# Rotary turns of the first projections as two fp32r passes over a high and a low part

### What does this kernel compute?

```python
def rotary(x, pos, rot_dim, base):
    half = rot_dim // 2
    inv = jnp.exp(-math.log(base) * jnp.arange(half, dtype=jnp.float32) * 2.0 / rot_dim)
    ang = pos.astype(jnp.float32)[..., None] * inv
    cos, sin = jnp.cos(ang)[:, :, None, :], jnp.sin(ang)[:, :, None, :]
    xf = x.astype(jnp.float32)
    x1, x2 = xf[..., :half], xf[..., half:rot_dim]
    out = jnp.concatenate([x1 * cos - x2 * sin, x1 * sin + x2 * cos, xf[..., rot_dim:]], axis=-1)
    return out.astype(x.dtype)
```

### What was edited?

In nsa, rq and rk, ScalarE makes a second, rounded copy of each rotary chunk (`ropehi`), VectorE subtracts it from the chunk in PSUM (`ropelo`), and a turn becomes two fp32r matmuls into the same bank with an fp32r copy of the permutation matrix. There are two slots of high and low parts, by the chunk's place in its block. A bank may be written again when the low part of its chunk is done. The second set of sine tables is made after nsa's last rotation, in place of before the first, and its sines are taken inside rq. The body of `trig_table` is that of the old loop.

```diff
@@ -207,6 +207,9 @@
         narrowT = rstd
         Pb = sb("Pb", [P, 2, S])
         posi = sb("posi", [P, S], I32, used[0])
+        ropehi = sb("ropehi", [P, 2, S], F32R, used[0] - 4 * KB)
+        ropelo = sb("ropelo", [P, 2, S], F32R, used[0])
+        permr = sb("permr", [P, 2 * P], F32R, R + 28 * KB)
         PT = sb("PT", [P, 2, S])
         SQ = [Pb[:, 0, :], Pb[:, 1, :], PT[:, 0, :], PT[:, 1, :]]
         selr = sb("selr", [P, 8], F32R)
@@ -260,6 +263,7 @@
         ada_landed = [sem(f"ada_landed{i}") for i in range(ADA_SLOTS)]
         mod_added, mod_turned, mod_summed = (sem(n) for n in ("mod_added", "mod_turned", "mod_summed"))
         trig_arg, trig_ready = sem("trig_arg"), sem("trig_ready")
+        rope_perm, rope_hi, rope_lo = sem("rope_perm"), sem("rope_hi"), sem("rope_lo")
         n_add, n_rcp, n_all = sem("n_add"), sem("n_rcp"), sem("n_all")
         lt_sq, lt_add, lt_sum, lt_root, lt_rcp, lt_all = (sem(n) for n in ("lt_sq", "lt_add", "lt_sum", "lt_root", "lt_rcp", "lt_all"))
         gf_sq, root_ready, dn_scaled = sem("gf_sq"), sem("root_ready"), sem("dn_scaled")
@@ -319,6 +323,20 @@
                         n_ms[name, v] = len(MS_EVENT)
                         MS_EVENT[len(MS_EVENT)] = post_event[name, kind, v]
         post_ms = lambda name, v: n_ms[name, v]
+        TWO_PASS = ("nsa", "rq", "rk")
+        N_ROPE, ROPE_SLOT, ROPE_BANK, ROPE_OUT, SLOT_TURNED = {}, {}, {}, {}, {}
+        turned = {}
+        for name in TWO_PASS:
+            v, g = 0, G0[name]
+            for b in BL[name]:
+                for c, chunk in enumerate(b[4] if b[0] == "B" else ()):
+                    if chunk[0] == "rope":
+                        N_ROPE[name, v], ROPE_SLOT[name, v], ROPE_BANK[name, v] = len(N_ROPE), c, (g + c) % 4
+                        SLOT_TURNED[name, v] = turned.get(c, 0)
+                        ROPE_OUT[g + c] = N_ROPE[name, v]
+                        turned[c] = post_event[name, "perm", v] + 1
+                        v += 1
+                g += n_out[b[0]]
         N_ROW_DMAS = 13
 
         OUT_DONE = {}
@@ -670,6 +688,8 @@
                 def bank(x):
                     if x >= 4:
                         pe.wait_ge(pj_ev, x - 3)
+                    if x - 4 in ROPE_OUT:
+                        pe.wait_ge(rope_lo, ROPE_OUT[x - 4] + 1)
                     if name in after_compress and x < G0[name] + 4 and x % 4 == 0:
                         pe.wait_ge(cm_hid, after_compress[name])
                     return x % 4
@@ -767,6 +787,16 @@
                             else:
                                 pe.wait_ge(pj_dve, post_event[name, "ms", v] + 1)
                             perm = c[4] if c[0] == "rope" else c[5]
+                            if name in TWO_PASS:
+                                pe.wait_ge(rope_lo, N_ROPE[name, v] + 1)
+                                if N_ROPE[name, v] == 0:
+                                    pe.wait_ge(rope_perm, 1)
+                                turn, half = permr[:, perm - C_PN:perm - C_PN + P], ROPE_SLOT[name, v]
+                                pe.matmul(ps[:, 4 + p % 4, :], turn, ropehi[:, half, :], start=True, stop=False)
+                                pe.matmul(ps[:, 4 + p % 4, :], turn, ropelo[:, half, :], start=False, stop=True)\
+                                  .then_inc(pj_post, 1)
+                                p += 1
+                                continue
                             pe.matmul(ps[:, 4 + p % 4, :], cst[:, perm:perm + P], st[:, v % 4, :], start=True, stop=True)\
                               .then_inc(pj_post, 1)
                         p += 1
@@ -1402,6 +1432,11 @@
                                         sc.wait_ge(pj_dve, MS_EVENT[msq - 4] + 1)
                                     a = sc.activation(SQ[msq % 4], o, ACT.Square)
                                     msq += 1
+                                if name in TWO_PASS:
+                                    if SLOT_TURNED[name, v]:
+                                        sc.wait_ge(pj_post, SLOT_TURNED[name, v])
+                                    sc.activation(ropehi[:, ROPE_SLOT[name, v], :], o, ACT.Copy, scale=scale)\
+                                      .then_inc(rope_hi, 1)
                                 a.then_inc(pj_ev, 1)
                                 v += 1
                             g += 1
@@ -1721,11 +1756,13 @@
                 sc.wait_ge(w_used, AT[name] + 4)
                 sc.activation(hidrow[0:62, kv, :], ps[0:62, 0, 0:256], ACT.Sigmoid).then_inc(cm_sig, 1)
 
-            projection("nsa", {2: lambda: [sines((tb, 0)) for tb in range(2)]})
+            sc.wait_ge(ld_rest, 16)
+            sc.activation(permr[:, :], cst[:, C_PN:C_PN + 2 * P], ACT.Copy).then_inc(rope_perm, 1)
+            projection("nsa", {2: lambda: sines((0, 0))})
             sc.wait_ge(pj_dve, PEND["nsa"])
             sc.wait_ge(pj_ev, GEND["nsa"])
             shift_dmas(0)
-            projection("rq")
+            projection("rq", {1: lambda: sines((1, 0))})
             sc.wait_ge(cm_blk, 1)
             shift_dmas(1)
             compress_sigmoids(0)
@@ -1858,6 +1895,20 @@
                     ve.scalar_tensor_tensor(out=xT[:, m, :], in0=xT[:, m, :], scalar=vec[:, V_FINAL + m:V_FINAL + m + 1],
                                             in1=rstd[:, :], op0=ALU.mult, op1=ALU.mult).then_inc(x_ready, 1)
 
+            def rope_lows(name, v0, v1):
+                scales = [c[5] for c in PLAN[name][0]]
+                for v in range(v0, v1):
+                    x, half = N_ROPE[name, v], ROPE_SLOT[name, v]
+                    ve.wait_ge(rope_hi, x + 1)
+                    o = ps[:, ROPE_BANK[name, v], :]
+                    hi = ropehi[:, half, :].bitcast(F32)
+                    if scales[v] == 1.0:
+                        ins = ve.tensor_tensor(ropelo[:, half, :], o, hi, ALU.subtract)
+                    else:
+                        ins = ve.scalar_tensor_tensor(out=ropelo[:, half, :], in0=o, scalar=scales[v], in1=hi,
+                                                      op0=ALU.mult, op1=ALU.subtract)
+                    ins.then_inc(rope_lo, 1)
+
             def trig_tables(b):
 
                 ve.wait_ge(ld_pos, 16 * (b + 1))
@@ -1865,26 +1916,36 @@
                 if b == 1:
                     ve.wait_ge(ff_ready, 12)
                 link(ve.tensor_copy(posf, posi[:, :]))
+                if b == 0:
+                    rope_lows("nsa", 0, 2)
+                    trig_table(b, 0)
+                    rope_lows("nsa", 2, 4)
+                else:
+                    trig_table(b, 0)
+                    trig_table(b, 1)
+
+            def trig_table(b, tb):
+
                 c1, c2 = 6.28125, 1.934051513671875e-03
                 c3 = 2 * math.pi - c1 - c2
                 ang, k = tmp[:, 0, :], tmp[:, 1, :]
...
+                link(ve.tensor_scalar(ang, posf, col(C_INV + 2 * b + tb), None, ALU.mult))
+                for f in range(2):
+                    r = trig[:, tb, f, :]
+                    link(ve.tensor_scalar(k, ang, 1 / (2 * math.pi), 0.25 if f == 0 else 0.0, ALU.mult, ALU.add))
...
 
             def projection(name, table_base, hooks={}):
 
                 chunks, turns = PLAN[name]
                 p, root, silu = P0[name], R0[name], SL0[name]
                 g = G0[name]
+                lows = [0, 4 if name == "nsa" else 0]
                 first_perm = [True]
                 for n in range(len(BL[name]) + 2):
                     if n in hooks:
@@ -1899,6 +1960,11 @@
                                                      ALU.mult).then_inc(pj_silu, 1)
                                     silu += 1
                         g += n_out[b[0]]
+                        if name in TWO_PASS and b[0] == "B":
+                            k = sum(c[0] == "rope" for c in b[4])
+                            if lows[0] >= lows[1]:
+                                rope_lows(name, lows[0], lows[0] + k)
+                            lows[0] += k
                     for kind, v in turns[n]:
                         c = chunks[v]
                         if kind == "ms":
@@ -1912,7 +1978,7 @@
                             root += 1
                         else:
                             if first_perm[0]:
-                                ve.wait_ge(trig_ready, table_base + 4)
+                                ve.wait_ge(trig_ready, table_base + (2 if name == "nsa" else 4))
                                 first_perm[0] = False
                             tb = c[3] if c[0] == "rope" else c[4]
                             ve.wait_ge(pj_post, p + 1)
@@ -2327,6 +2393,8 @@
             ve.tensor_copy(cmask[:, S - P:S], col(C_CAUSAL, P)).then_inc(masks_ready, 1)
             split_small(0)
             projection("nsa", 0)
+            ve.wait_ge(pj_dve, PEND["nsa"])
+            trig_table(0, 1)
             compress_blocks(0)
             projection("rq", 0)
             compress_hidden(0)
```

(10 more changed lines are left out.)

### What did one profiled run look like?

One profiled execution on the slowest core, in us unless ns is written; L12 is line 12 of the kernel. 1 busy time (PEld: TensorE's weight loads), 2 busy tenths in 40 slices (PEclk: granted clock), 3 DMA queues, 4 the chain that ended last, 5 costly groups with the idle time before them and its releaser, 6 DMA issues.

```text
span 2064.6 us, 25917 instructions
## 1 busy us (share of the span) xinstructions
PE 2001.4 (97%) x9460; PEld 1577.6 (76%) x9460; DVE 932.4 (45%) x1500; ACT 729.9 (35%) x1213; POOL 795.4 (39%) x333
## 2 busy tenths in 40 slices
PE   6999899999999999999999999998899999999999
PEld 5778556688888888888888887774667888888887
DVE  5753655433632454467751115677973332111211
ACT  5233455533431232332323224435444333222321
POOL 3355331144454345344544443230122434454342
PEclk8999999999999999999999999997999999999999
DMA  6345021134757467548533342220122433333341
GB/s 167 92 112 143 21 52 42 35 92 112 183 132 196 128 183 199 142 130 218 147 102 82 102 102 63 71 62 20 32 52 63 101 82 82 102 102 83 100 103 60
DMA packets 156614, 211.16 MB, mean 102 GB/s; under 512 B 15432, under 2 KB 133736, under 8 KB 156392
## 3 DMA queue, kind: packets, MB, share of 16 engines
q1 hardware_dynamic: 140672, 166.37, 32.2%
q10 hardware_dynamic: 15848, 43.51, 7.2%
HBM read 206.69 MB, written 2.10 MB: 101 GB/s over the span
## 4 chain that ended last, share of the span: by engine, by line
PE 51%; issue 29%; POOL 12%; DVE 5%; ACT 1%; ACTq 0%; POOLq 0%; DVEq 0%
PE ps L595 16%; PE ps L597 16%; PE ps L596 16%; POOL wlo L559 11%; DVE top L2173 1%; DVE score L2175 1%; PE ps L1003 1%; DVE ps L2067 1%; PE ps L1024 0%; PE ps L1044 0%; PE ps L856 0%; PE ps L638 0%; PE ps L762 0%; PE ps L1039 0%; PE ps L650 0%
## 5 line engine op out<-in xcount | busy, mean ns | idle before, releaser
L559 POOL TENSOR_TENSOR wlo<-raw,whi 128x1024 fp32r<-128x1024 f32 (+1 forms) x317 | 780.1, 2476 | 1209.7 <-ACT whi L1289 1180.8
L595 PE MATMUL ps<-hhi,whi 128*128 128x512 f32 x1488 | 591.7, 398 | 5.7 <-DVE hlo L1816 3.0
L597 PE MATMUL ps<-hhi,wlo 128*128 128x512 f32 x1488 | 581.6, 391 | 0.0
L596 PE MATMUL ps<-hlo,whi 128*128 128x512 f32 x1488 | 581.5, 391 | 0.0
L1289 ACT ACTIVATE whi<-raw 128x1024 fp32r<-128x1024 f32 x309 | 316.3, 1054 | 369.8 <-PE ps L597 354.8
L595 PEld LDWEIGHTS ps<-hhi,whi 128*128 128x128 f32 x1488 | 280.7, 189 | 71.7 <-issue 13.2
L597 PEld LDWEIGHTS ps<-hhi,wlo 128*128 128x128 f32 x1488 | 280.6, 189 | 59.5
L596 PEld LDWEIGHTS ps<-hlo,whi 128*128 128x128 f32 x1488 | 280.8, 189 | 56.9 <-issue 1.4
L595 PE MATMUL ps<-hidhi,whi 128*128 (+1 forms) x608 | 236.6, 389 | 0.0
L597 PE MATMUL ps<-hidhi,wlo 128*128 (+1 forms) x608 | 236.5, 389 | 0.0
L596 PE MATMUL ps<-hidlo,whi 128*128 (+1 forms) x608 | 236.5, 389 | 0.0
(11 more groups left out here) (374 smaller groups left out, 2441.5 us busy)
## 6 DMA issues: line engine op xcount, KB each, us to landing
raw<-in_ffn_w SPq DMA_DIRECT2D x264, 256.0 KB, 3.8
raw<-in_w_in SPq DMA_DIRECT2D x154, 256.0 KB, 3.9
trig<-in_ada_w ACTq DMA_DIRECT2D x72, 512.0 KB, 4.5
raw<-in_w_up SPq DMA_DIRECT2D x64, 256.0 KB, 3.9
raw<-in_w_down SPq DMA_DIRECT2D x64, 256.0 KB, 4.0
raw<-in_w_out SPq DMA_DIRECT2D x32, 256.0 KB, 3.8
xrow<-in_x ACTq DMA_DIRECT2D x4, 512.0 KB, 6.4
raw<-in_cmp_k_w SPq DMA_DIRECT2D x8, 256.0 KB, 3.8
```

The source lines that it names most:

```text
L559: last = pool.tensor_tensor(lo, src, hi.bitcast(F32), ALU.subtract)
L595: pe.matmul(out_, lhi, rhi, start=first, stop=False)
L596: pe.matmul(out_, lhi, rlo, start=False, stop=False)
L597: return pe.matmul(out_, llo, rhi, start=False, stop=last)
```

### How fast was the old version?

| what | us |
|---|---|
| median of 3 runs | 2063.51 (2062.55 to 2064.85) |
| profiled execution, own time | 2066.57 |
| its span | 2064.6 |
| TensorE busy | 2001.4 (97%) |
| VectorE, GpSimd, ScalarE busy | 932.4, 795.4, 729.9 |

### What did the forecast say?

The prediction took TensorE to bound the first projections. Its terms, -2.8 + 2.7 + 1.2 + 2, made about +3 us, less a little slack later: 2065.5 us, range 2060 to 2070.

### What happened to the run time?

Change in run time: +0.27%.

The changed kernel took 2070.12 us in the median of 20 runs, beside 2063.27 us for the kernel before in 20 runs taken with them. The ratio is 1.0027 with a 95% interval of 1.0020 to 1.0033, so the change costs about 5.6 us (4.1 to 6.8). One of the 20 runs of the changed kernel took 2315.01 us at a granted clock of 0.81 and is not in the ratio. The bare medians differ by 6.9 us, the means of the other runs (2069.40 and 2063.81) by 5.6. The profiled execution took 2070.26 us. Its span is only 3.7 us longer than that of before, whose profiled execution (2066.57 us) was itself 3.3 us above its median. TensorE is busy for less time in a longer span (1988.8 us after 2001.4): it waits more.

What follows compares the result with a forecast made beforehand.

Steps and rivals of the forecast that it cites:

- The saving: In the fifteen turns of nsa, rq and rk, two fp32r passes save 0.40 us per turn, 6.1 us in all.
- The hand-over behind rq and rk: At the end of rq and rk, the longer chain takes about 3.6 us against 3.0; each loses 0.6 instead of gaining 1.6.
- The start of the vs block: Before the four-bank vs block, TensorE waits for both ks low parts, about 3.1 us against 0.45: 2.7 lost.
- The collision with GpSimd: A VectorE operation on the path takes 2.71 instead of 0.69 us during a GpSimd weight split; one hit, about 2 us, likely.
- The tables: Delaying the second sine tables costs nothing on TensorE.
- a little slack later: After the first projections, slack takes a little off the loss of about +3 us, giving 2065.5 us.
- the sum of +3 us: Whole kernel: -2.8 (nsa turns) + 2.7 (vs block) + 1.2 (rq and rk) + 2 (GpSimd hit), about +3 us.
- 0.1 us saved in nsa: In nsa, the seven turns save 2.8 us, and the wait before the vs block loses 2.7 of it.

### Why was the prediction right in range, and which of its terms were not?

The forecast was 2065.5 us, in a range from 2060 to 2070, with a change within 0.2% as the likeliest outcome and 0.30 for a kernel slower by more. The measured ratio, +0.27%, puts the 2063.5 us of the kernel before at 2069.1, inside the range near its upper end; the bare median of 2070.12 is a hair above it. The cost of 5.6 us is more than twice the forecast 2.

**The main cause.** ScalarE comes later to the weights of the stage behind rq and behind rk. No other block covers this place. The way from the first turn to the next projection ends in both kernels with TensorE waiting for GpSimd, which makes the low parts of three weight slabs one right behind the other, and GpSimd can start only when ScalarE has copied out the first high part. In the changed kernel ScalarE has two high copies to make before that, and the first of them waits for a turn to free its slot. GpSimd's first split so came 3.27 us after the first turn instead of 1.81, which is 1.46 of the 1.62 us by which the whole way grew, from 10.05 to 11.67 us, behind rq and again behind rk, although the turns themselves need 1.5 us less of TensorE there. With float32 turns in rq and rk, and the rest of the change kept, both ways were back at 10.05 us and the kernel took 0.9992 (0.9984 to 1.0001) of the time before, against 1.0027 (1.0020 to 1.0033) for the whole change. With four high and low slots in place of two, so that a high copy need not wait for the turn of the block before, the split came after 2.31 us, the way was 10.72 us and the kernel took 1.0002 (0.9992 to 1.0011). These two places cost 3.2 us in the trace; the rest of the measured 5.6 us is lost far behind them, as told under "What came after".

**The saving.** The prediction took 0.40 us per turn, 6.1 us in all. The trace has 1.17 us for two turns and the pass behind them, where two fp32 turns and that pass took 1.94, so 0.39 per turn. This held.

**The hand-over behind rq and rk.** The prediction gave 3.6 us for the chain of high copy, copy, high copy, low part and last turn, where the fp32 turns had taken 3.0, and so a loss of 0.6 us for each projection. The trace has 3.66: the size was right, but it was not what ended the way. What the prediction left out is that ScalarE also splits the weights of the compression that comes next, and does so behind the two high copies, 2.1 us after the block instead of 0.7. TensorE then waited 0.64 and 1.36 us for weights that GpSimd had not yet split, instead of 0.78 once. Each projection lost 1.62 us, and not 0.6.

**The start of the vs block.** Before this block, the one in all four banks behind the two ks chunks, the prediction held that the kernel lost 2.7 us. The wait was 2.62 us, but its baseline was wrong: the kernel before already waited 1.77 us there, on a copy whose `st` buffer VectorE, busy with both sets of tables, had not yet freed. The step from the end of the ks block to the vs block only grew from 2.78 to 3.25 us. To it came something that the prediction did not have. After the wait of 2.62 us the granted clock fell to 0.50 until about 80.6 us, which cost 1.5 us more. The two together, 2.0 us, come near the 2.7 by chance.

**The collision with GpSimd.** The prediction put 2 us on one low part caught behind a weight split. None was: all fifteen low parts took 0.68 to 0.69 us, seven of them while GpSimd was splitting. Two of the seven, in the timeline of VectorE and GpSimd in the changed kernel:

```profile
143.61 3.11 POOL L577 TENSOR_TENSOR wlo<-raw,whi 128x1024 fp32r<-128x1024 f32 x1 [5.41 <-ACT whi L1319]
144.37 1.28 DVE L1908 SCALAR_TENSOR_TENSOR ropelo<-ps,ropehi 128x512 fp32r<-128x512 f32 x2
```

A low part reads one operand from PSUM and one from SBUF. The first product of a rotation reads both from SBUF, and took 2.70 us beside a split at 66.50 us and 0.69 without one at 59.90. The Trainium skill, page "SBUF — State Buffer", section "Who interferes with whom", says just this: an instruction of VectorE with at most one SBUF input, outside the modes with two ports, does not contend with GpSimd, while one with two SBUF inputs contends with an instruction of GpSimd that reads SBUF, as a split does. The trace agrees, with 0.69 us for the low parts and 2.70 us for the product.

**The tables.** The prediction had the move of the second sine tables cost nothing. It gains: with it alone the vs block started with no wait, and TensorE was 1.95 us ahead of the kernel before at the first pass of rvg. The whole change hides that gain. From the starts of rvg, the tables gave 1.95 us, two passes in nsa took back 1.47 and two passes in rq and rk another 3.46, which makes the 2.98 us by which the changed kernel was late there. Of each of these figures 0.2 to 0.3 us is a difference between the traces that is there at 45 us already, before the first turn.

**What came after.** The prediction let the loss shrink by a little slack later. In the traces it went from 3.0 to 1.6 us by the start of the sparse attention's products at 268 us, but not by slack that these runs show: from 237 to 240.4 us the granted clock was 0.51 in the traced run of the kernel before and 1.00 in that of the changed kernel. Then the loss grew: at 919 us two sums on VectorE stood beside two weight splits on GpSimd and took 6.9 us instead of 2.6, TensorE waited 2.32 us for a late weight at 947 us and ran at the half clock behind it, 4.1 us in all. With the last 24 modulation sums left out of both kernels that wait and the fall of the clock behind it were gone, and the two kernels differed by 2.5 us in their means instead of 5.6 (medians 2.7 instead of 6.9). A bare delay that made TensorE as late at the first pass of rvg did not bring the wait about, and cost 2.5 us (0.4 to 4.5).

What sets the traces with the late wait apart from those without it is which of the two engines came first. In the kernel before, and in those with the tables moved alone, with two passes in nsa alone and with the bare delay, the first sum began 0.17 to 0.28 us ahead of the first split and took 1.28 us. In the changed kernel and in that with four slots VectorE waited 0.15 and 0.53 us for the sum's load to land; the sum began 0.04 us ahead of the split and 0.35 us behind it, and took 3.52 and 3.14 us. Why the load landed later in these two, and how often it does, stays open with one trace of each.

So the range held, and partly by luck: the sum of +3 us agrees with the 2.98 us by which the changed kernel was late at the first pass of rvg, but its terms do not. Where it had 0.1 us saved in nsa, 1.2 lost behind rq and rk and 2 lost to the collision, the traces have about 0.4 saved in nsa (with the gain of the tables, and the fall of the clock against it), 3.2 lost behind rq and rk, and no collision of that kind. The rest of the 5.6 us is a second, remote loss.

### What carries over to other kernels?

Price a cheaper instruction together with everything that must now happen before it, and look for the places where the producer's chunk is the last of its stage: there the hand-over is paid in full. Ask as well what else the engine in the hand-over does next, here the weight copies of the following stage, and which wait ends last there: behind rq it was the one for split weights, so what counted was when ScalarE came to the weights. Copying the weights ahead of the high copies was not tried. And take the waits that already stand at such a place into the baseline, since a change that removes one and adds another shows only the difference.

### What did the runs show of the hardware?

TensorE fell to half clock, 1.2 instead of 2.4 GHz, after a wait of 2.62 us before the vs block, which followed the two passes of a turn, and after one of 2.32 us at 947 us, which followed sixteen narrow products in 1.6 us; each fall cost another 1.5 to 1.6 us. After waits of 1.77 us (the kernel before) and 1.63 us (the kernel with four slots) at the same place as the first, and after the same narrow products with no wait (the kernel before), the granted clock stayed at 1.00. The Trainium skill, page "TensorE: Matmul & The Clock Gate", section "What's actually happening", names these two levels and ties them to how busy TensorE has been. The trace agrees as to the levels: 0.50 in the stretch from 78 to 80 us, and 1.00 in the same stretch without the long wait.

Two sums on VectorE of 1.28 us each took 6.86 us beside two weight splits of GpSimd that ran from 918.69 to 924.42 us: the first sum took 3.52 us and the first split, begun 0.04 us behind it, its usual 2.40; the second sum ended 1.1 us after the second split. In the kernel before, the first sum began 0.28 us ahead of the first split and took its 1.28 us, and the split took 3.24. The second sum, begun while that split ran, took 1.92 us. Which of the two engines came first there goes along with a difference of 4 us on TensorE 29 us later.
